# A later load of the constants and three moves in VectorE's order in a hybrid decoder layer

### Which function is being tuned?

```python
h = rmsnorm(x, norm1_g)
proj = h @ w_in                       # a1, a2, z, xbc, dt_raw, u, v
ga = a1 * jax.nn.sigmoid(a2)          # conformer branch
ca, new_hist_a = causal_dwconv(hist_a, ga, conf_conv_w, conf_conv_b)
y_a = jax.nn.silu(layernorm(ca, conf_ln_g, conf_ln_b)) @ conf_w_out
xbc_c, new_hist_ssm = causal_dwconv(hist_ssm, xbc, ssm_conv_w, ssm_conv_b)
xbc_c = jax.nn.silu(xbc_c)            # -> xs, B, C of the state-space branch
y_ssd, new_h = ssd(xh, dt, a_neg, B, C, h_ssm)
y_b = rmsnorm((y_ssd + ssm_d * xh) * jax.nn.silu(z), ssm_norm_g) @ ssm_w_out
y_c = (gelu(u) * chunk_spatial(layernorm(gelu(v)), w_s, b_s)) @ gmlp_w_out
gates = jax.nn.sigmoid(h @ w_gate + b_gate)
mixed = gates[0] * y_a + gates[1] * y_b + gates[2] * y_c
x = x + mixed @ w_o
x = x + (silu(causal_dwconv(up_gate)) * up_value) @ ffn_w_down
```

### What was edited?

The constants (identity, masks, 128 x 531) are loaded behind unit 4 instead of behind unit 2. The high part of unit 4 is made in two instructions of 1,024 columns, and TensorE waits for the second half only at the unit's third block. On VectorE the last state-space convolution (11) runs at the end of slot 13 instead of in slot 14, that is before the low part of unit 17; the row weighting runs in slot 29 instead of 28, that is behind the input of gate 5 and the low part of unit 33; the first mixed low part runs in slot 35 instead of 36, that is before the low part of unit 40. The squares of y are written to another place, since the row weighting now reads `xdt` later.

```diff
+IN_HALVES = END["a1"] + 1
+HI_DONE = [HI_COUNT[u] + (u >= IN_HALVES) for u in range(UNITS)]
...
         def split_lo(e, u):
...
-                e.wait_ge(w_hi, HI_COUNT[u])
+                e.wait_ge(w_hi, HI_DONE[u])
...
-            unit(2)
+            for u in range(2, 5):
+                unit(u)
             load(consts[:, :], ins["consts"], "consts_landed")
-            for u in range(3, RAW):
+            for u in range(5, RAW):
                 unit(u)
...
-                act.activation(w_part(u, 0)[:, cols], raw(u)[:, cols], ACT.Copy).then_inc(w_hi, 1)
+                for cols in (slice(0, 2 * BANK), slice(2 * BANK, UB * BANK)) if u == IN_HALVES else (cols,):
+                    act.activation(w_part(u, 0)[:, cols], raw(u)[:, cols], ACT.Copy).then_inc(w_hi, 1)
...
-                act.activation(xdt, yv, ACT.Square, accum_out=stat(SS_Y, R)).then_inc(sem("y_sq"), 1)
+                act.activation(tok[0:R, 2:4].rearrange("p a n -> p (a n)"), yv, ACT.Square, accum_out=stat(SS_Y, R))\
+                    .then_inc(sem("y_sq"), 1)
...
-                    pe.wait_ge(w_hi, HI_COUNT[u])
+                    pe.wait_ge(w_hi, HI_DONE[u] - (u == IN_HALVES))
...
+                        if u == IN_HALVES and (wp, xp) == PASSES[0] and j == UB // 2:
+                            pe.wait_ge(w_hi, HI_DONE[u])
...
-                13: [lambda: x_weighted(2), lambda: x_weighted(3), lambda: conv_x(10)], 14: [lambda: conv_x(11)],
+                13: [lambda: x_weighted(2), lambda: x_weighted(3), lambda: conv_x(10), lambda: conv_x(11)],
...
-                27: [lambda: lo_of(br_f[:, 4:8], 4, "c_hi", 1, "c_lo")], 28: [y_rows, weighted_rows], 31: [split_y],
+                27: [lambda: lo_of(br_f[:, 4:8], 4, "c_hi", 1, "c_lo")], 28: [y_rows], 29: [weighted_rows], 31: [split_y],
...
-            plan.setdefault(s1 - 1, []).insert(0, lambda: lo_of(by_block(tr[0], R), 0, "mx_hi", 1, "mx_lo"))
+            plan.setdefault(s1 - 2, []).insert(0, lambda: lo_of(by_block(tr[0], R), 0, "mx_hi", 1, "mx_lo"))
```

### Where does the old version spend its time?

The page is one execution under the profiler, slowest core; times in us unless marked ns, Lnnn a source line. Parts: engine busy times, 40 slices in busy tenths (PEclk is TensorE's granted clock), DMA queues, the critical chain, the costliest instruction groups (busy, mean ns, idle before and its releaser), DMA issues.

```text
span 332.8 us, 4072 instructions; the slowest of 8 cores (329.3 to 332.8 us)
## 1 busy us (share of the span) xinstructions
PE 320.8 (96%) x1461; PEld 209.3 (63%) x1461; DVE 271.2 (81%) x332; ACT 225.4 (68%) x314; POOL 62.5 (19%) x91
## 2 busy tenths in 40 slices
PE   8998999999999999899999999999999999999993
PEld 6533798998998765456655544545565555556562
DVE  1538979998596968699996998997789989899861
ACT  1467529227535797797499566555998899899652
POOL 1000079859881000600001500000000000000010
PEclk9999999997999999999999999999999999999999
DMA  7999999108005299989999987899999999999801
GB/s 173 279 332 325 245 352 335 48 10 245 2 2 216 77 311 247 343 329 321 307 326 341 335 323 266 264 338 265 317 328 329 357 339 341 350 343 341 297 10 34
DMA packets 14788, 86.04 MB, mean 259 GB/s; under 512 B 2620, under 2 KB 2964, under 8 KB 5353
## 3 DMA queue, kind: packets, MB, share of 16 engines
q1 hardware_dynamic: 13188, 82.35, 75.2%
q10 hardware_dynamic: 1579, 3.43, 3.4%
HBM read 84.16 MB, written 1.61 MB: 258 GB/s over the span
## 4 chain that ended last, share of the span: by engine, by line
PE 53%; DMA 12%; ACT 11%; DVE 10%; issue 6%; SPq 6%; ACTq 0%; DVEq 0%
PE ps L1027 33%; DMA w_raw<-in_weights 12%; PE ps L1053 10%; ACT w_hi_part L531 5%; SPq L370 5%; DVE w_lo L329 3%; PE ps L1007 3%; PE ps L1049 2%; PE ps L1067 2%; SPq L382 1%; PE ps L1171 1%; DVE cscr L1445 1%; DVE gates L1629 1%; DVE gates L1623 1%; ACT gates L788 1%
## 5 line engine op out<-in xcount | busy, mean ns | idle before, releaser
L329 DVE TENSOR_TENSOR w_lo<-w_raw,w_hi_part 128x2048 fp32r<-128x2048 f32 (+2 forms) x53 | 110.9, 2108 | 17.4 <-ACT w_hi_part L531 17.1
L531 ACT ACTIVATE w_hi_part<-w_raw 128x2048 fp32r<-128x2048 f32 (+2 forms) x53 | 91.9, 1748 | 24.9 <-DMA w_raw<-in_weights 14.8
L1027 PE MATMUL ps<-w_hi_part,xs_main 128*70 128x512 f32 (+1 forms) x198 | 55.1, 419 | 2.0 <-ACT tok L636 2.0
L1027 PE MATMUL ps<-w_hi_part,br 128*70 128x512 f32 x184 | 53.9, 429 | 0.0
L1027 PEld LDWEIGHTS ps<-w_hi_part,xs_main 128*70 128x70 f32 (+1 forms) x198 | 30.4, 158 | 19.1 <-issue 4.2
L1053 PE MATMUL ps<-xs_pre,w_hi_part 128*128 128x390 f32 x160 | 41.7, 342 | 0.0
L1027 PEld LDWEIGHTS ps<-w_hi_part,br 128*70 128x70 f32 x184 | 25.1, 140 | 21.5 <-issue 8.6
L1053 PEld LDWEIGHTS ps<-xs_pre,w_hi_part 128*128 128x128 f32 x160 | 29.4, 189 | 0.3
L444 POOL TENSOR_SCALAR tap_product<-line_a,params 128x100 f32<-128x100 f32 (+2 forms) x31 | 28.1, 907 | 2.9
L1053 PE MATMUL ps<-xs_pre,w_lo 128*128 128x390 f32 x80 | 27.2, 340 | 0.0
L1027 PE MATMUL ps<-w_lo,xs_main 128*70 128x512 f32 (+1 forms) x92 | 26.2, 405 | 0.2 <-DVE w_lo L329 0.2
(11 more groups left out here) (261 smaller groups left out, 503.9 us busy)
## 6 DMA issues: line engine op xcount, KB each, us to landing
w_raw<-in_weights SPq DMA_DIRECT2D x61, 1024.0 KB, 15.1
more_raw<-in_weights SPq DMA_DIRECT2D x12, 1024.0 KB, 13.9
work<-in_x_pre SPq DMA_DIRECT2D x2, 780.0 KB, 13.1
w_raw<-in_weights SPq DMA_DIRECT2D x4, 256.0 KB, 6.2
w_raw<-in_weights SPq DMA_DIRECT2D x2, 512.0 KB, 10.4
gates<-in_b_gate ACTq DMA_DIRECT2D x1, 840.0 KB
rows<-in_rows SPq DMA_DIRECT2D x1, 536.0 KB, 25.2
h_pre<-in_x_main SPq DMA_DIRECT2D x2, 256.0 KB, 4.6
```

The lines of the kernel that those rows point to most:

```text
L329: e.tensor_tensor(w_part(u, 1)[:, cols], raw(u)[:, cols], w_part(u, 0)[:, cols].bitcast(F32), ALU.subtract).then_inc(w_lo_done, 1)
L531: act.activation(w_part(u, 0)[:, cols], raw(u)[:, cols], ACT.Copy).then_inc(w_hi, 1)
L1027: mm = pe.matmul(acc[ACC[name]][0:lhs.shape[-1]], lhs, w_part(u, wp)[:, j * BANK:(j + 1) * BANK], start=(k == 0 and (wp, xp) == PASSES[0] ...
```

### How fast was the old version?

| | before |
|---|---|
| time, median of 3 runs | 335.3 us (334.65 to 336.03) |
| the profiled execution's own time | 334.67 us |
| its span, slowest core (all cores) | 332.8 us (329.3 to 332.8) |
| TensorE matmul busy | 320.8 us (96%) |
| VectorE busy | 271.2 us (81%) |
| ScalarE busy | 225.4 us (68%) |
| GpSimd busy | 62.5 us (19%) |
| HBM traffic | 84.16 MB read, 1.61 MB written |

### What was predicted before the run?

TensorE was taken to bound the kernel, its waits only some 7 us. Gains of 0 (front), 0.9 us (convolution) and 0 to 0.3 us (row weighting, mixed low part) summed to 0.9 to 1.2 us: 334.3 us, range 332.6 to 335.6.

### What happened to the run time?

Faster: a run takes 0.64% less time than it did.

The changed kernel takes 333.31 us (median of 20 runs) against 335.57 us before (20 runs). The ratio is 0.9936 with a 95% interval of 0.9921 to 0.9951, that is 2.15 us less (the medians differ by 2.26 us).

The account below looks back on a forecast made before the run.

Parts of the forecast that it names:

- three steps: Later constants: 0 gained; convolution run sooner on VectorE: 0.9 us; row weighting and mixed low part moved: 0 to 0.3 us.
- The likeliest case: Whole kernel: time within 0.5% of the kernel before, chance 0.67; faster by over 0.5% had 0.27.
- the last convolution: VectorE before unit 17's low part: run 1.7 us sooner, ends TensorE waits of 0.8 + 0.2 + 0.2 us; gain 0.9 us.
- the mis-sized term: Low part of unit 17, pushed from 130.94 to about 132.7: ends about 0.3 us after TensorE wants it.
- The third wait: TensorE's wait at the segments (L1193), 0.2 us, claimed to end when the convolution runs sooner.
- the front is worth 0: Load order up to 52.6 us: units 3 and 4 land some 0.9 us sooner, but a later wait leaves 0 gained.
- The first half: Unit 7 has the same bytes ahead of it; through its low part and the dt sums it holds TensorE at 52.6 us.
- The second half: At 52.6 us, where the dt sums hold TensorE, TensorE is already 0.3 us early.
- the halves do not help: Unit 4's high part in two instructions: no help, since the sigmoid stands behind both.
- the row weighting and the mixed low part give 0 to 0.3 us: Gate 5 and mixed rows: waits of 0.8 + 0.4 us close, but the wait moves to VectorE's last mixed sum.
- The way to a slower time: Mixed low part makes VectorE idle for ScalarE's high part, unit 17's low part later than estimated: about 336.5 us.
- the four places aimed at: TensorE waits: 2.0 us for the sigmoid, 0.8 at prefix-row transposes (SiLU), 0.8 at gate 5, 0.4 at mixed low part.

### Why was the prediction right in its direction and range, and where it missed?

The prediction was 334.3 us with a range of 332.6 to 335.6; 333.31 us was measured. The direction was right. The range held the time, but it holds the 335.57 us of the kernel before as well, so that says little. The likeliest case was put within 0.5%, and the gain came out at 0.64%, about twice the size expected. Of three steps one held, one had its size wrong, and one was wrong.

**The main cause is the last convolution.** Run on VectorE before the low part of unit 17 instead of behind it, it ends TensorE's waits for the SiLU and for the gate rows. The stretch from unit 17 to gate 0 fell from 6.51 to 5.23 us with this move alone and the next one from 37.92 to 37.72, and the cores' spans fell by 1.42 us (plus or minus 0.57), where the whole change measured 2.15 us. The prediction had this mechanism but 0.9 us for it: it took the closed waits as 1.2 us and charged 0.3 us for the low part of unit 17 coming late. That charge was the mis-sized term. TensorE took that low part 2.32 us after it started the unit, against 2.24 us before, so the cost was 0.08 us. Of the waits, the one for the SiLU gave 0.91 us (listed as 0.8) and the one for the gate rows 0.32 us (listed as 0.2). Some 0.2 us more came in the stage behind, in steps of 0.1 us and less that are not listed as waits.

The third wait that the move was to end, for GpSimd's product ahead of the segments, the matmuls of the state-space branch that take it (listed as 0.2 us), did not close: that step gave 0.12 us. VectorE now runs the low part of unit 17 beside the product, which takes 3.51 us instead of 2.06, and the segments still start 0.05 to 0.06 us after its end. From the last transpose to the first segment TensorE takes 0.41 us there, and 0.11 us at the next group of the same instructions, where nothing holds it. By these two steps an estimated 0.3 us of the move's gain is still lost to the product.

**The step that failed: "the front is worth 0".** The front is the later load of the constants, by which ScalarE's sigmoid comes sooner and TensorE waits less for it. The prediction said that unit 7 has the same bytes ahead of it as before, that VectorE's sums behind it, which make dt for the state-space branch, hold TensorE's transposes at 52.6 us, and that TensorE is already 0.3 us early there. The first half holds within the scatter (the sums end at 51.81 us in the mean of the cores with the old load order and at 51.23 with the new). The second half was read on one core, the slowest of the profile, and does not hold for the others: with the old load order only 2 of 16 cores waited there for the sums, and the other 14 reached the point 0.2 to 2.4 us after VectorE was done. On those cores TensorE itself is the limit, and what it gains at the sigmoid it can keep. Core 4 of the kernel before shows it, in its timeline:

```profile
28.42 1.06 ACT L531 ACTIVATE w_hi_part<-w_raw 128x1024 fp32r<-128x1024 f32 x1 [2.09 <-DMA w_raw<-in_weights]
...
31.59 1.91 ACT L531 ACTIVATE w_hi_part<-w_raw 128x2048 fp32r<-128x2048 f32 x1
...
33.41 0.67 ACT L636 ACTIVATE tok<-ps,stats 128x512 f32<-128x512 f32 x1
...
34.22 3.63 PE L1027 MATMUL ps<-w_hi_part,xs_main 128*128 128x512 f32 x8 [1.82 <-ACT tok L636]
```

```profile
51.27 0.16 DVE L1394 TENSOR_TENSOR small<-ps,rows 70x16 f32<-70x16 f32 x1
...
53.80 0.60 PE L1067 MATMUL ps<-consts,tok 128*128 128x128 f32 x4
```

TensorE waits 1.82 us for the sigmoid, and later starts the transposes at 53.80, 2.37 us after the sums were done at 51.43, with no wait before them. On this core TensorE lost more than the wait: behind it its granted clock was 0.55 from 34.2 to 38.0 us, mostly its lower level (1.2 of 2.4 GHz), and eight matmuls took 3.63 us there, against 2.10 us after the change. One other of the 16 cores fell to that level as well behind its wait of 2.28 us (0.67 from 34 to 38 us). Without these two cores the lag behind the sums is at most 1.9 us. After the change the same core reads:

```profile
26.54 1.06 ACT L535 ACTIVATE w_hi_part<-w_raw 128x1024 fp32r<-128x1024 f32 x1 [1.04 <-DMA w_raw<-in_weights]
...
30.12 1.99 ACT L535 ACTIVATE w_hi_part<-w_raw 128x1024 fp32r<-128x1024 f32 x2
...
32.02 0.67 ACT L640 ACTIVATE tok<-ps,stats 128x512 f32<-128x512 f32 x1
...
32.83 2.10 PE L1034 MATMUL ps<-w_hi_part,xs_main 128*128 128x512 f32 x8
```

The high part of unit 3 starts sooner, with it the table load, unit 4's high part and the sigmoid, and the wait of 1.82 us is gone. In the mean of the cores compared, the high part of unit 3 starts 1.2 us sooner, the sigmoid 1.1 us, the transposes 0.8 us (plus or minus 0.6; 0.6 without the two cores of the lower clock). With the later load and the two halves alone, the spans were 0.68 us shorter (plus or minus 0.52). By the start of unit 17 the traces no longer show it clear of the scatter of the cores (0.49 us, plus or minus 0.7), so the size of this gain is less sure than its sign.

The prediction's remark that the halves do not help is borne out by these rows: both halves (1.99 us against 1.91 in one) stand ahead of the sigmoid, and TensorE's first block of unit 4 comes behind the sigmoid. The Trainium skill, page "Perfetto Trace Analysis", section "Optimizing Scalar/DVE Operations", says that breaking up instructions may let work end sooner where ScalarE or VectorE cause bubbles on another engine; here what caused the bubble stood behind both halves in the same queue, so by these rows no bubble could close by that. The halves were not run without the load order.

**The step that held: the row weighting and the mixed low part give 0 to 0.3 us.** Both waits closed (0.8 and 0.4 us), and TensorE waited 0.8 us for the mixed sums and 0.3 us for a low part of y instead. From the products of the state-space rows to the second mixed transpose it took 43.69 us with these moves alone, 43.76 us before; the time was the same (ratio 1.0008, 0.9974 to 1.0042). VectorE is all but full there (three gaps of 0.4 to 0.5 us in some 35 us up to the last mixed sum, on the slowest core after), and a permutation of its instructions ahead of the last mixed sum does not bring that sum forward. The Trainium skill, page "PSUM — Partial Sum Buffer", section "Engine vs sequencer instructions", says that the queues of ScalarE, VectorE and GpSimd are strictly first in, first out; the rows of the kernel after agree, where the low part of unit 40 (215.45) holds back the last sums (217.11 and 217.89).

The way to a slower time that the prediction named, VectorE idle for ScalarE's high part of the mixed rows and a late low part of unit 17, did not come about: in the kernel after the mixed low part follows the low part ahead of it without idle time, and unit 17's is 0.08 us late.

**Open:** in the one pair of profiles the last stage, from the mixed rows to the second half of the down projection, is 1.0 us longer after the change (90.6 against 89.6 us), and TensorE waits on more cores for rows that ScalarE copies out (0.2 to 1.1 us on seven of eight cores, before 0.2 to 0.6 us on three); on the slowest core some of these copies stand behind high parts that ScalarE starts late, waiting for a load. That looks like a gain that the loads take back. But in the later profiles, each with one part of the change taken out or in, that stage took 90.8 to 91.3 us whatever was changed, and the kernel before was not traced beside them; the parts measured there add up to no less than the whole change. Whether part of the gain is lost there is not settled.

### What carries over to other kernels?

Before a gain is written off because a later wait will take it back, look whether that wait stands on all cores: the slowest core of one profile can be the exception (2 of 16 here). Where an in-order engine is full up to the result that others wait for, an exchange among its instructions ahead of that result only moves the wait; an exchange across a stretch in which the engine was idle, as with the convolution, brings the result forward. Such a move can also put work beside another engine's and slow that, as it did GpSimd's product. A list of waits is not a list of gains: of the four places aimed at, the convolution gave back more than its listed waits, the sigmoid a part, and the other two next to nothing.

### What did the runs show of the hardware that was not expected?

GpSimd's product for the segments (70 x 1120) took 2.06 us before, when VectorE stood idle beside it, and 3.51 us after, when VectorE ran the low part of unit 17 in the same stretch; it was 3.51 us with the convolution alone as well. One of its small copies behind it took 0.29 us before and 1.82 us after. The product ends 1.92 us after VectorE's low part does (136.18 against 134.26), about its own time of 2.06, as if it had waited for the low part to end; spans on GpSimd are rough, and the reason was not tested. TensorE's segments start at 136.24, directly behind the product.

TensorE can lose more at a wait than the wait itself. On core 4 before, after 1.82 us of waiting for the sigmoid, the granted clock was 0.55 from 34.2 to 38.0 us, mostly the lower of its two levels (1.2 of 2.4 GHz), and eight matmuls took 3.63 us, against 2.10 us after the change. It does not follow each time: on four other cores, after waits of 2.0 to 2.2 us at the same place, the clock stayed at 1.00.
